# Float32 square sums of four tiles in the final norm, one statistics matmul for each group

**Trace summary.** How to read it: one execution, slowest core, us unless ns; L and a number is a source line. 1 busy time by engine, 2 the same in 40 slices (tenths; PEclk the granted TensorE clock), 3 DMA queues, 4 the chain that set the end, 5 groups by cost and what they waited for, 6 DMA issues and landing times.

```text
span 925.1 us, 13153 instructions; the slowest of 8 cores (921.2 to 925.1 us)
## 1 busy us (share of the span) xinstructions
PE 879.4 (95%) x4492; PEld 404.1 (44%) x4492; DVE 450.3 (49%) x686; ACT 313.4 (34%) x478; POOL 39.1 (4%) x64
## 2 busy tenths in 40 slices
PE   3598999999999999999999999999999999999996
PEld 0133444444444444444444444444444444444465
DVE  2754646666665656657741221471124522122556
ACT  3564866565522222237751111101110011112323
POOL 0012200000000000000110000000000000000000
PEclk9699999999999999999999999999999999999999
DMA  8986479341657635294007112230122212110225
GB/s 251 282 206 158 97 141 194 77 94 17 189 115 276 179 112 140 68 197 123 1 4 134 35 34 46 47 71 9 35 46 46 46 35 34 35 33 3 91 100 175
DMA packets 29155, 91.93 MB, mean 99 GB/s; under 512 B 3233, under 2 KB 13729, under 8 KB 24866
## 3 DMA queue, kind: packets, MB, share of 16 engines
q1 hardware_dynamic: 23618, 59.26, 21.2%
q0 software_dynamic: 5184, 31.57, 19.7%
q10 hardware_dynamic: 288, 0.26, 0.1%
HBM read 105.73 MB, written 8.39 MB: 123 GB/s over the span
## 4 chain that ended last, share of the span: by engine, by line
PE 86%; DMA 5%; SPq 2%; DVE 2%; issue 1%; ACT 1%; POOL 0%; DVEq 0%; ACTq 0%; POOLq 0%
PE ps L351 65%; PE ps L976 16%; DMA arena<-wada 3%; PE ps L662 3%; SPq L420 2%; DMA arena<-w 1%; DVE arena L333 1%; ACT arena L330 1%; PE ps L514 1%; DMA arena<-xc 1%; DVE arena L337 1%; PE ps L444 0%; POOL arena L461 0%; ACT L330 0%; DMA outT<-arena 0%
## 5 line engine op out<-in xcount | busy, mean ns | idle before, releaser
L351 PE MATMUL ps<-arena 128*128 128x512 bf16 (+1 forms) x3028 | 662.3, 380 | 9.9 <-DMA arena<-cb 2.8
L351 PEld LDWEIGHTS ps<-arena 128*128 128x128 bf16 (+1 forms) x3028 | 296.5, 98 | 370.1 <-issue 16.4
L333 DVE TENSOR_TENSOR arena<-ps,arena 128x512 bf16<-128x512 f32 (+1 forms) x156 | 107.6, 691 | 305.1 <-PE ps L351 221.7
L330 ACT ACTIVATE arena<-arena 128x512 bf16<-128x512 f32 (+4 forms) x217 | 135.7, 651 | 150.1 <-DVE arena L337 81.5
L337 DVE SCALAR_TENSOR_TENSOR arena<-ps,arena 128x512 f32<-128x512 f32 (+2 forms) x184 | 133.4, 727 | 99.5 <-PE ps L976 53.2
L330 ACT ACTIVATE arena<-ps 128x512 f32<-128x512 f32 x110 | 65.3, 595 | 303.5 <-PE ps L351 303.3
L976 PE MATMUL ps<-arena 128*128 128x512 bf16 (+1 forms) x800 | 157.9, 353 | 0.0
L330 ACT ACTIVATE arena<-ps,arena 128x512 f32<-128x512 f32 (+1 forms) x125 | 81.9, 688 | 129.4 <-PE ps L351 113.3
L333 DVE TENSOR_TENSOR arena<-arena 128x512 f32<-128x512 f32 (+2 forms) x170 | 105.9, 651 | 36.3 <-ACT arena L330 22.9
L976 PEld LDWEIGHTS ps<-arena 128*128 128x128 bf16 x800 | 78.3, 98 | 74.3
L337 DVE SCALAR_TENSOR_TENSOR arena<-arena 128x512 f32<-128x512 f32 (+2 forms) x75 | 51.8, 698 | 22.7 <-ACT arena L330 18.2
(11 more groups left out here) (18 smaller groups left out, 38.8 us busy)
## 6 DMA issues: line engine op xcount, KB each, us to landing
arena<-wada SPq DMA_DIRECT2D x48, 512.0 KB, 7.0
arena<-w POOLq DMA_DIRECT2D x21, 1024.0 KB, 10.5
arena<-arena SPq DMA_DIRECT2D x64, 130.0 KB, 2.8
arena<-xc SPq DMA_DIRECT2D x8, 1024.0 KB, 10.2
arena<-xc SPq DMA_DIRECT2D x4, 2048.0 KB, 17.0
arena<-wd POOLq DMA_DIRECT2D x8, 768.0 KB, 7.0
outT<-arena SPq DMA_DIRECT2D x24, 256.0 KB, 2.2
arena<-w POOLq DMA_DIRECT2D x6, 512.0 KB, 9.1
```

What stands on the lines that cost most here:

```text
L330: sch.op("act", lambda e: e.activation(out=out, in_=in_, func=func, **kw), reads=reads, writes=writes)
L333: sch.op(eng, lambda e: e.tensor_tensor(out=out, in0=in0, in1=in1, op=op), reads=reads, writes=writes)
L351: fns.append(lambda e, lt=lt, rh=rh, i=i: e.matmul(bank[b], lhsT=lt, rhs=rh, start=(i == 0), stop=(i == n - 1)))
```

**Starting point.**

| | before |
| --- | --- |
| median of 3 runs | 924.08 us (923.49 to 924.59) |
| profiled execution, slowest core | 926.79 us, its span 925.1 us |
| spans of the 8 cores in it | 921.2 to 925.1 us |
| TensorE busy (matmuls) | 879.4 us, 95% of the span |
| VectorE busy | 450.3 us, 49% |
| ScalarE busy | 313.4 us, 34% |
| chain that ended last | 86% TensorE |

**Task.**

```python
def _rmsnorm(x, g):
    xf = x.astype(jnp.float32)
    y = xf * lax.rsqrt(jnp.mean(xf * xf, axis=-1, keepdims=True) + RMS_EPS)
    return (y * g.astype(jnp.float32)).astype(x.dtype)

def reference(x, c, ...):
    ...
        x = x + gt1[:, None, :] * mixed
        h2 = _modulate(_rmsnorm(x, norm2_g[l]), sh2, sc2)
        f_g, f_u = jnp.split(h2 @ w_gu[l], 2, axis=-1)
        ffn = (jax.nn.silu(f_g) * f_u) @ w_down[l]
        x = x + gt2[:, None, :] * ffn
    return _rmsnorm(x, final_g)
```

**Modification.** In the final norm ScalarE writes its squares in float32, and VectorE sums four of them: three additions, the last of which writes bfloat16. One statistics matmul takes each group of four, two for a piece instead of eight. In the last piece the second group is split: tiles 4 to 6 are summed, and tile 7 is squared to bfloat16 and has a matmul of its own, three in all. Sixteen larger buffers hold the squares (float32, with the bfloat16 sum laid over the first of its group). The second norm keeps its pairs and its order. A statistics matmul has a unit number at which it falls due; for a sum that is two units after its last tile (three in the pieces of 256 tokens), as before.

```diff
--- before.py
+++ after.py
@@ -282,7 +282,10 @@
         NOT = 8
         ot_i = {"i": 0}
         otile_sem = [dsem("d_ot%d" % i) for i in range(NOT)]
-        NT_F = norm_temps(94208, (O_H + 16384 - M, O_H + 24576 - M), "f")
+        NT_F = norm_temps(94208, (86016, 102400), "f")
+        fo = [O_H + 16384 + i * 2048 for i in range(8)] + [M + o + i * 2048 for o in (86016, 102400) for i in range(4)]
+        NT_F.sq, NT_F.sq32 = [bfap(o, TU) for o in fo], [f32ap(o, TU) for o in fo]
+        NT_F.B_sq = [xbuf("fq%d" % i, o, 2048) for i, o in enumerate(fo)]
         otile = [f32ap(O_H + i * 2048, TU) for i in range(NOT)]; B_ot = [xbuf("ot%d" % i, O_H + i * 2048, 2048) for i in range(NOT)]
         O_CVP, O_GCS, O_ACC, O_V = 16384, 32896, 36992, 81152
         CW = 2 + S
@@ -497,22 +500,55 @@
 
         def norm_pipe(pieces, order, unit, mode, filler=None, pops=1, lag=2):
             t = NT_F if mode == "final" else NT_N
-            pair = mode != "final"
-            NS = KD // 2 if pair else KD
-            left = [NS] * len(pieces)
+            G = 4 if mode == "final" else 2
+            ends = [[m for m in range(KD) if m % G == G - 1] for _ in pieces]
+            if mode == "final" and G > 1:
+                ends[-1] = sorted(ends[-1] + [KD - 2])
+            nred = [0] * len(pieces)
             reds, adds, tasks = [], [], []
+
+            wide = mode == "final" and G > 1
+
+            def slot(m, pi, f32=False):
+                s = (pi % 2) * 8 + m
+                return (t.sq32 if f32 else t.sq)[s][:, 0:pieces[pi][2]], t.B_sq[s]
+
+            def alone(m, pi):
+                return m in ends[pi] and (m == 0 or m - 1 in ends[pi])
+
+            def head(m, pi):
+                while m > 0 and m - 1 not in ends[pi]:
+                    m -= 1
+                return m
 
             def sq(m, pi):
                 xk, B_x = xpiece(m, pieces[pi])
-                s = (pi % 2) * 8 + m
-                ACT(t.sq[s][:, 0:pieces[pi][2]], xk, AF.Square, [B_x], [t.B_sq[s]])
+                s, B_s = slot(m, pi, wide and not alone(m, pi))
+                ACT(s, xk, AF.Square, [B_x], [B_s])
+                if m == 0 or m - 1 in ends[pi]:
+                    if m in ends[pi]:
+                        reds.append((m, pi))
+                else:
+                    adds.append((m, pi))
+
+            def add_tiles():
+                while adds:
+                    m, pi = adds.pop(0)
+                    (s0, B0), (s1, B1) = slot(m - 1, pi, wide), slot(m, pi, wide)
+                    if m in ends[pi]:
+                        o, B_o = slot(head(m, pi), pi) if wide else (s1, B1)
+                        TT(o, s0, s1, ALU.add, [B0, B1], [B_o])
+                        reds.append((m, pi))
+                    else:
+                        TT(s1, s0, s1, ALU.add, [B0, B1], [B1])
 
             def red(m, pi):
-                n, b, s = pieces[pi][2], 6 + pi % 2, (pi % 2) * 8 + m
-                first, last = left[pi] == NS, left[pi] == 1
-                left[pi] -= 1
-                sch.pe_group([lambda e: e.matmul(bank[b][:, 0:n], lhsT=ones_d, rhs=t.sq[s][:, 0:n], start=first, stop=last)],
-                             reads=[t.B_sq[s], B_cst], writes=[B_bank[b]])
+                n, b = pieces[pi][2], 6 + pi % 2
+                s, B_s = slot(head(m, pi) if wide else m, pi)
+                first, last = nred[pi] == 0, nred[pi] == len(ends[pi]) - 1
+                nred[pi] += 1
+                sch.pe_group([lambda e: e.matmul(bank[b][:, 0:n], lhsT=ones_d, rhs=s, start=first, stop=last)],
+                             reads=[B_s, B_cst], writes=[B_bank[b]])
                 if last:
                     rs, B_rs = t.rstd[pi % 2][:, 0:n], t.B_rstd[pi % 2]
                     ACT(rs, bank[b][:, 0:n], AF.Ln, [B_bank[b], B_vec], [B_rs], bias=vcol(C_EPSR))
@@ -525,38 +561,41 @@
                     if tasks:
                         tasks.pop(0)()
 
-            def add_pairs():
-                while adds:
-                    m, pi = adds.pop(0)
-                    s, n = (pi % 2) * 8 + m, pieces[pi][2]
-                    TT(t.sq[s][:, 0:n], t.sq[s - 1][:, 0:n], t.sq[s][:, 0:n], ALU.add, [t.B_sq[s - 1], t.B_sq[s]], [t.B_sq[s]])
-                    reds.append((m, pi))
-
+            due = []
+
+            def step(i):
+                while due and due[0][0] <= i:
+                    red(*due.pop(0)[1])
+
+            def collect(i, d):
+                while reds:
+                    due.append((i + d, reds.pop(0)))
+
+            i = 0
             for (m, pi) in order:
                 unit(m, pieces[pi])
-                if len(reds) >= (1 if pair else lag if pieces[pi][2] == TU else lag + 1):
-                    red(*reds.pop(0))
-                add_pairs()
+                step(i)
+                d = lag if pieces[pi][2] == TU else lag + 1
+                add_tiles()
+                collect(i, max(1, d - 1) if G > 1 else d)
                 sq(m, pi)
-                if pair:
-                    if m % 2 == 1:
-                        adds.append((m, pi))
-                else:
-                    reds.append((m, pi))
+                collect(i, d)
                 pop(pops)
+                i += 1
             if filler is not None:
                 state = {"u": 0}
 
                 def after():
                     state["u"] += 1
-                    add_pairs()
+                    add_tiles()
+                    collect(0, 0)
                     if state["u"] == 2:
-                        while reds:
-                            red(*reds.pop(0))
+                        step(10 ** 9)
                     pop(2)
                 filler(after)
-            while reds:
-                red(*reds.pop(0))
+            add_tiles()
+            collect(0, 0)
+            step(10 ** 9)
             pop(len(tasks))
 
         def stages():
```

**Forecast.** The prediction took TensorE to bound the last stage: 5.0 us of statistics matmuls removed, less 0.9 us given back by VectorE's lag, leaves 4.1 us, so 919.9 us, range 918.5 to 921.9.

**Effect.** Change in run time: -0.53%.

| | before | after |
| --- | --- | --- |
| time | 924.29 us (median of four runs) | 919.7 us (two runs, 919.65 and 919.70) |
| ratio to before | | 0.9947, 95% interval 0.9931 to 0.9963 |
| median span of the 8 cores, profiled execution | 921.8 us | 917.2 us |
| TensorE busy, matmuls | 879.4 us, 4492 | 872.6 us, 4463 |
| VectorE busy, instructions | 450.3 us, 686 | 464.0 us, 715 |

Executions in which a die ran at a lower clock are left out of all times here. The kernel became 4.6 to 4.9 us faster.

The account below looks back on a forecast made before the run.

Parts of the forecast that it names:

- The terms removed: Last stage, TensorE's chain: removed statistics matmuls save 3.96 us in 512-token pieces, 0.66 and 0.44 us in 256-token ones, together 5.0 us.
- Additions in the long pieces: Pieces of 512 tokens: VectorE's additions, at most 0.65 us each, fit easily into units of 2.6 us.
- The wait in the first short piece: First 256-token piece: VectorE needs about 1.45 us against 1.31 us; one or two statistics matmuls wait 0.1 us.
- The late last eviction: End of the last stage: VectorE's lag no longer melts away, so the last eviction comes 0.7 us late.
- The sum: Whole kernel: 5.0 us saved less 0.9 us given back leaves 4.1 us, so 919.9 us.
- The way it could have ended slower: VectorE's lag delays all eleven groups' statistics matmuls 0.65 us each, 7.2 us against 5.0 saved: 926.3 us; slower: chance 0.04.

**Why the prediction was right.**

The kernel became faster because 29 statistics matmuls (those that add squares to a piece's sum over channels) left TensorE, which the last stage (the down projection of the last tiles, from its first matmul to the end of its last unit) waits for from its start to its end. Before, each of them that stood ahead of the last unit took 0.22 us of TensorE's unbroken chain in a piece of 512 tokens and 0.11 us in a short piece of 256; the stage on one core fell from 89.61 to 85.08 us. With the same number of matmuls put back as multiplications by zeros, free of waits, and the float32 additions still there, the stage took 89.61 us again and the kernel 0.9998 of the time before (0.9987 to 1.0008). That settles it against the rival that TensorE was saved its waits for single squares.

- *The terms removed.* The forecast took 18 matmuls of 0.22 us and ten of 0.11 us off the chain, 5.0 us, and nothing for those that run while the last square is awaited. With the additions left out, the stage took 84.74 us, which is 4.87 us less than before, so the term was right within 0.2 us. The rest is a miscount: of the four matmuls that stood ahead of the last unit in the last short piece, one still stands there, the one for the sum of the first four tiles (and four stood behind that unit, not three). So nine went and not ten. In the trace 12 matmuls of 512 columns take 2.59 us, 0.216 us each, and 12 of 256 columns 1.31 us, 0.109 us each, at a granted clock of 1.00; 18 x 0.216 + 9 x 0.109 = 4.87 us, as measured. The Trainium skill, "TensorE: Matmul & The Clock Gate", section "Wait — 56ns, not 53.3ns?", gives 215.7 ns from start to start, and the trace agrees; the 131 ns that its section "Back-to-back issue gap" gives for sustained streams of 512 columns doesn't appear here.
- *Additions in the long pieces.* The forecast held them to be free. They were: four units follow each other in 10.36 us with no gap, and with groups of four in the pieces of 512 tokens alone the stage was 85.72 us, 3.9 us of the gain.
- *The wait in the first short piece.* The forecast said that VectorE can't quite keep up there (1.45 us of work for a unit of 1.31 us) and that one or two matmuls wait 0.1 us. VectorE took 1.39 us for a unit with an addition; one matmul found its sum late, and with the additions left out the stage was 0.34 us shorter. Right in kind, somewhat too small.
- *The late last eviction.* (An eviction is VectorE's scaling and adding of a unit's result.) This step failed: 0.7 us were forecast for a lag of VectorE that lasts to the end, and the last eviction began 0.1 us after its unit's end, waiting for it. The mis-sized term is VectorE's work in the second short piece. An addition was put at 0.4 us, close to its recorded duration of 0.41 us, but the next instruction starts 0.33 us after it, so that a unit takes 1.12 us against TensorE's 1.31 us and gives back 0.19 us of the lag. And the first tile of a group needs no addition: such a unit takes 0.79 us and gives back 0.52 us. How the 0.7 us were made up the prediction doesn't say, so what each of the two is worth of the miss stays open. By the Trainium skill, "VectorE: DVE Perf Modes", section "The TRN2 errata — SBUF-src ops pay a fixed extra latency per instruction", a float32 addition lasts (N+151)/0.96 ns, 424 ns for 256 elements, by my estimate; the row's 0.41 us agrees, and neither is the pace.
- *The sum.* 0.9 us of give-back were forecast and 0.34 us were there, so the kernel came out at 919.7 us, beside a forecast of 919.9 us from 5.0 - 0.9. (The forecast's three terms of removed matmuls add up to 5.06 us, not 5.0.) The measured ratio puts the gain at 4.9 us, the times and the cores' spans at 4.6 us, where 4.1 us were forecast. That the times agree within 0.2 us is partly luck: the median of the kernel before came out 0.2 us higher than the one the forecast started from.
- *The way it could have ended slower.* VectorE's lag was a real danger, if not at this size. With each addition of the two short pieces done twice, eleven instructions and 5.0 us of VectorE's time more, three statistics matmuls of the stage waited 0.7 to 1.0 us each, the last eviction came 0.9 us after its unit's end, and the kernel took 1.0008 of the time before (0.9999 to 1.0018): the whole gain was gone. Against the changed kernel, 2.8 us were lost in the stage and 2.0 us behind it; that the final multiplications begin late explains 1.1 us of the latter, and the rest, in the last stores, wasn't pursued.

**What to carry to other kernels.**

Where one engine's chain is unbroken, small instructions interleaved with its main work cost their full time, and moving them to an engine with room pays that, less what the other engine's lag gives back (4.87 us less 0.34 us here); look for the room in each stretch, in the short pieces above all, where fixed work per unit weighs most. Budget the other engine by the distance from start to start of its instructions, not by their durations, and ask whether the lag melts away before the last unit. Here VectorE was slower than TensorE in a unit with an addition of the first short piece (1.39 against 1.31 us) and faster in the second (1.12 us), and that was enough; eleven more instructions ate the whole gain.

**What the runs showed of the hardware.**

Two things stand out. A VectorE instruction can begin before the recorded end of the one ahead of it: in the two short pieces of the changed kernel, where it didn't wait for another engine, 0.07 to 0.09 us before the end of an addition of 256 elements in float32, and as much before that of a multiplication over 512.

And the cores of one execution enter the last stage at different times, as the chains of the profiled core 6 and of core 7 of the kernel before show (the first line is cut off at the end of the stretch asked for; the starts count):

```profile
826.55 5.61 PE ps L976 x26
```
```profile
822.78 7.77 PE ps L976 x36
```

They are 3.8 us apart, nearly as much as the change is worth; the other seven cores of that execution entered within 1.6 us of each other. The stage was equally long on all eight, so which core is the slowest was settled before it. Differences of some tenths of a microsecond were read from the stage's length on one core, which agreed to 0.01 us between two kernels with the same matmuls, and not from the spans.
